# Sample attention of a hybrid decoder step: TensorE scores five samples of the selected branch and VectorE three, where each scored four

## The chip, the cores and the metric

The kernel runs on one core of a Trainium2 chip. The metric is device time in microseconds (us) of one launch. Profiled rows come from one execution of the kernel taken by the hardware profiler; their times are counted from the start of its span. PE is TensorE, PEld its weight loads, DVE is VectorE, ACT is ScalarE, POOL is GpSimd, SP is SyncE.

## The reference

One inference step of a hybrid decoder layer is computed for a prompt of 2048 rows and for eight samples of one new row each, with 2048 cached rows (16 pages of 128) and a window of the last 512. Four mixers work on the normalised rows, and an output projection puts them together. The change is inside the fourth mixer for the eight samples: sparse attention with four heads of width 64 and three branches, each with its own keys and values.

```python
def nsa_core(q, qpos, kc, vc, ks, vs, kw, vw, kpos, gates):
    s_c = jnp.einsum('nqhd,ncd->nqhc', q, kc) * scale          # compressed blocks
    p_c = masked_softmax(s_c, cvalid[None, :, None, :])
    o_c = jnp.einsum('nqhc,ncd->nqhd', p_c, vc)
    p_sel = block_importance(p_c.sum(axis=2), ns)
    _, idx = lax.top_k(score, n_sel)                           # 16 blocks of 64 rows
    ksel = jax.vmap(lambda k, t: k[t])(ks, tok)                # selected rows of the pages
    s_s = jnp.einsum('nqhd,nqkd->nqhk', q, ksel) * scale
    o_s = jnp.einsum('nqhk,nqkd->nqhd', masked_softmax(s_s, smask), vsel)
    s_w = jnp.einsum('nqhd,nkd->nqhk', q, kw) * scale          # window of 512 rows
    o_w = jnp.einsum('nqhk,nkd->nqhd', masked_softmax(s_w, wmask), vw)
    return gates[..., 0:1] * o_c + gates[..., 1:2] * o_s + gates[..., 2:3] * o_w
```

## The kernel before

The program is a row of stages with a barrier of all engines between them: `stage_prepare`, `stage_trunk` (projections and three mixers), `stage_gather`, `stage_choice`, `stage_attention` (the prompt's sparse attention), `stage_sample_attention`, `stage_output` (the output projection). Inside a stage each engine runs its own list, written out by hand, and semaphores join the lists. The change touches `stage_sample_attention` alone.

That stage scores all 16 pages of every sample and puts the choice of blocks in as a mask, so that the selected branch needs no gather. With 8 samples (`NS`), 16 pages (`PAGES`) and 4 heads (`H`) there are 512 columns of scores on 128 partitions. They are made in two ways:

- On TensorE, for samples 0 to `N0`-1. A batch is eight pages of one sample: `keys` (L2562) transposes them by 8 matmuls into PSUM, ScalarE copies the result out (`keys_out`, L2512), and `scores` (L2574) multiplies it with the queries of the sample by 4 matmuls into the bank `S_ps`. The list `batches` holds two such batches for a sample of the selected branch, and four batches of the window branch for two samples each (`W_ps`). TensorE does the keys of a batch, then the scores of the one ahead of it.
- On VectorE, for the last `ND` samples. TensorE spreads the queries of two samples over all partitions by a matmul with ones (L2614), ScalarE copies them to `wide_q` (L2517). `dots` then does a quarter of a sample, four pages: a product of 1024 columns (L2691) and a sum over the 64 of each head (L2693) into `part`.

VectorE's list runs the compressed branch and the choice of blocks with two quarters in between (`dots(0, 1)`, `dots(1, 2)`), then six quarters, `first_max(0)` of the window scores (L2696, which waits until semaphore `scd` has counted `WIN_DONE` batches), a quarter, `row_max(0)` (L2700), two, `subtract(0)` (L2705 to L2708), five, and `combine(0)` of the window branch (L2714 to L2723). On TensorE `pool_max(0)` (L2580) and `spread_max(0)` (L2584) stand between the last batches, then come the matmul that spreads the mask (L2647) and `pool_values(0)` (L2593, L2598), whose semaphore `av` lets `combine(0)` start. After it VectorE adds the mask to both kinds of scores (L2774 to L2777) and does the same softmax for the selected branch: `first_max(1)`, `pool_max(1)` and so on to `pool_values(1)` on TensorE and `combine(1)` on VectorE, which ends the stage.

Pages of samples 0, 1, 4 and 5 (`EARLY`) were loaded during the stage before. Those of samples 2, 3, 6 and 7 (`LATE`) are loaded in this stage by `fetch`, half of each sample's pages from SP's queue and half from POOL's, in the order 2, 6, 3, 7; each consumer waits for all pages of a sample.

Of the kernel before, what the change touches and what calls it, by code (L numbers as in the profile page):

```python
# [7 lines left out]
ALU = mybir.AluOpType  # L8
# [9 lines left out]
NS = 8  # L18
# [6 lines left out]
H, HD = 4, 64  # L25
PAST = 2048
PAGES = PAST // P
# [2384 lines left out]
def pages(k, n):  # L2412
    return k.early[:, EARLY.index(n)] if n in EARLY else k.late[:, LATE.index(n)]
# [17 lines left out]
def stage_sample_attention(nc, k, sem):  # L2431
# [4 lines left out]
    with ExitStack() as ctx:  # L2436
        def sb(name, shape, dt=F32):
            return ctx.enter_context(nc.sbuf_tensor(name, shape, dt))
        kT = sb("kT_s", [P, 4, 4 * P])
        k.late = sb("late_pages", [P, len(LATE), PAGES, P])  # L2440
        ND, N0 = 4, NS - 4
        spread_q, wide_q = sb("spread_q", [HD, ND, H, HD]), sb("wide_q", [P, ND, H, HD])
        prods, part = sb("prods", [P, 2, 4, H, HD]), sb("part_s", [P, ND, PAGES, H])

        win = k.tm[:, 0:11, :].rearrange("p t c -> p (t c)")[:, 0:NS * GW * P].rearrange("p (n g c) -> p n g c", n=NS, g=GW)
# [14 lines left out]
        prob = sb("prob_s", [P, NS * PAGES * H])  # L2460
# [4 lines left out]
        z = {n: sem("d_" + n) for n in names}  # L2465
# [3 lines left out]
        block = ctx.enter_context(nc.Block())  # L2469
        S_ps, W_ps, B_ps = k.ps[:, 0, :], k.ps[:, 1, :], k.ps[:, 2, :]  # L2470

        batches = ([("sel", n, b8) for n in (0, 1) for b8 in range(2)] + [("win", n, 0) for n in range(0, NS, 2)]
                   + [("sel", n, b8) for n in (2, 3) for b8 in range(2)])
        WIN_DONE = 4 + NS // 2
        NE = len(batches)

        def pages_of(e):
# [5 lines left out]
        def wait_pages(eng, n):  # L2483
            if n in EARLY:
                eng.wait_ge(early_in[n], 16 * PAGES)
            else:
                for landed in late_in[n]:
                    eng.wait_ge(landed, 16 * PAGES // 2)
# [6 lines left out]
        @block.sync  # L2495
        def _(sp):
            fetch(sp, 0)
            for i in range(NWO):
                load_w_out(k, sp, i, sem(f"w_out_in{i}"))
            for t in range(2):  # L2500
                load_y(k, sp, t, sem(f"first_y{t}"))

        @block.scalar
        def _(act):
            def load_win(n):
                act.dma_start(win[:, n], k.io["cache_win"][0, n].rearrange("(g p) s d -> p g (s d)", p=P)).then_inc(win_in[n], 16)

            def keys_out(e):
                act.wait_ge(z["ktr"], e + 1)
                if e >= 4:  # L2510
                    act.wait_ge(z["scd"], e - 3)
                nc.scalar.copy(kT[:, e % 4, :], k.ps[:, 3 + e % 2, :]).then_inc(z["kcp"], 1)  # L2512

            for half in range(2):
                load_win(half)
                act.wait_ge(z["wide"], half + 1)
                nc.scalar.copy(wide_q[:, 2 * half:2 * half + 2].rearrange("p n h d -> p (n h d)"), B_ps).then_inc(z["wide_cp"], 1)  # L2517
            keys_out(0)
            keys_out(1)
            load_win(2)  # L2520
            act.wait_ge(z["ex"], 1)
            nc.scalar.activation(pc[:, 0:M], k.ps[0:Q, 6, 0:M], ACT.Exp, scale=SCALE, bias=st[:, 1:2], accum_out=st[:, 2:3]).then_inc(z["ex"], 1)
            for e in range(2, NE):
                keys_out(e)
                for n in {2: (3,), 3: (4, 5), 4: (6,), 5: (7,)}.get(e, ()):
                    load_win(n)
                if e == NE - 2:
                    act.wait_ge(z["sub"], 1)
                    n = NS * GW * H
                    nc.scalar.activation(prob[:, 0:n], prob[:, 0:n], ACT.Exp, scale=SCALE)  # L2530
                    nc.scalar.activation(pnew[:, :], pnew[:, :], ACT.Exp, scale=SCALE).then_inc(z["exd2"], 1)
            act.wait_ge(z["sub"], 2)
            nc.scalar.activation(prob[:, :], prob[:, :], ACT.Exp, scale=SCALE)
            nc.scalar.activation(pnew[:, :], pnew[:, :], ACT.Exp, scale=SCALE).then_inc(z["exd2"], 1)
# [11 lines left out]
        def _(pe):  # L2546
            m = nc.tensor
            one = k.ones

            def keys(e):  # L2550
                kind = batches[e][0]
                if kind == "sel":
                    wait_pages(pe, batches[e][1])
                else:
                    for n in (batches[e][1], batches[e][1] + 1):
                        pe.wait_ge(win_in[n], 16)
                if e >= 2:
                    pe.wait_ge(z["kcp"], e - 1)
                for j, (n, g) in enumerate(pages_of(e)):
                    src = (pages(k, n) if kind == "sel" else win[:, n])[:, g:g + 2, 0:HD]  # L2560
                    for odd in range(2):
                        last = m.matmul(k.ps[odd * HD:(odd + 1) * HD, 3 + e % 2, j * P:(j + 1) * P], src[:, odd, :], k.ident[:, :],  # L2562
                                        start=True, stop=True)
                last.then_inc(z["ktr"], 1)

            def scores(e):
                pe.wait_ge(z["kcp"], e + 1)
                if e == 0:
                    pe.wait_ge(z["q_two"], 1)
                kind = batches[e][0]  # L2570
                bank, per = (S_ps, PAGES) if kind == "sel" else (W_ps, GW)
                for j, (n, g) in enumerate(pages_of(e)):
                    at = (n * per + g) * H
                    last = m.matmul(bank[:, at:at + 2 * H], kT[:, e % 4, j * P:(j + 1) * P],  # L2574
                                    q2[:, n, :, :].rearrange("p a h -> p (a h)"), start=True, stop=True)
                last.then_inc(z["scd"], 1)

            def pool_max(i):
                pe.wait_ge(z["rmx"], i + 1)
                m.transpose(k.ps[0:Q, 5, 0:P], cmax[:, :], k.ident[:, :]).then_inc(z["mt"], 1)  # L2580

            def spread_max(i):
                pe.wait_ge(z["dgd"], i + 1)
                m.matmul(k.ps[:, 6, 0:Q], one[0:Q, :], dg[:, :], start=True, stop=True).then_inc(z["mb"], 1)  # L2584
# [25 lines left out]
            for half in range(2):  # L2610
                pe.wait_ge(z["spread"], 1)
                if half:
                    pe.wait_ge(z["wide_cp"], 1)
                m.matmul(B_ps, one[0:HD, :], spread_q[:, 2 * half:2 * half + 2].rearrange("k n h d -> k (n h d)"),  # L2614
                         start=True, stop=True).then_inc(z["wide"], 1)
                keys(half)
            pe.wait_ge(z["csc"], 1)
            pe.wait_ge(z["sn"], 1)
# [16 lines left out]
            for e in range(4, NE):  # L2635
                keys(e)
                scores(e - 1)
                if e == WIN_DONE + 1:
                    pe.wait_ge(z["osum"], 1)
                    pool_max(0)  # L2640
                elif e == WIN_DONE + 2:
                    spread_max(0)
# [13 lines left out]
        def _(dve):  # L2656
            v = nc.vector
# [25 lines left out]
            def dots(first, upto):  # L2683
                for c in range(first, upto):
                    i, b4 = divmod(c, 4)
                    n = N0 + i
                    if b4 == 0:
                        wait_pages(dve, n)
                        dve.wait_ge(z["wide_cp"], i // 2 + 1)
                    at, tile = pages(k, n)[:, 4 * b4:4 * b4 + 4, 0:HD], prods[:, b4 % 2]  # L2690
                    link(v.tensor_tensor(tile, at.rearrange("p g (o d) -> p g o d", o=1).broadcast_to([P, 4, H, HD]),  # L2691
                                         wide_q[:, i].rearrange("p (o h) d -> p o h d", o=1).broadcast_to([P, 4, H, HD]), ALU.mult))
                    link(v.tensor_reduce(part[:, i, 4 * b4:4 * b4 + 4, :], tile, AX.X, ALU.add))  # L2693
# [65 lines left out]
                            gts[:, :, 0:12:3], ALU.mult).then_inc(z["osum"], 1)  # L2759
            w4 = W_ps[:, 0:NS * GW * H].rearrange("p (n g h) -> p n g h", n=NS, h=H)  # L2760
            s4 = prob[:, :].rearrange("p (n g h) -> p n g h", n=NS, h=H)
            dots(2, 8)
            dve.wait_ge(z["scd"], WIN_DONE)
            first_max(0, w4)
            dots(8, 9)
            row_max(0)
            dots(9, 11)
            subtract(0, 1, GW, w4)
            dots(11, 16)
            combine(0, 1)  # L2770
            dve.wait_ge(z["bias_mm"], 1)
            dve.wait_ge(z["scd"], NE)
            c = N0 * PAGES * H
            v.tensor_copy(prob[:, 0:c], B_ps[:, 0:c]).then_inc(z["added"], 1)  # L2774
            dve.wait_ge(z["added"], 1)
            v.tensor_tensor(prob[:, 0:c], S_ps[:, 0:c], prob[:, 0:c], ALU.add)
            v.tensor_tensor(prob[:, c:2 * c], B_ps[:, c:2 * c], part[:, :, :, :].rearrange("p n g h -> p (n g h)"), ALU.add).then_inc(z["added"], 1)  # L2777
            dve.wait_ge(z["added"], 2)
            first_max(1, s4)
            row_max(1)  # L2780
# [267 lines left out]
```

## Time and profile before

| what | us |
|---|---|
| median of three runs | 1891.44 |
| the three runs | 1893.71, 1890.17, 1891.44 |
| the profiled execution | 1891.73 |
| its span | 1890.1 |
| PE busy in it | 1720.7 (91%) |
| DVE busy in it | 1062.9 (56%) |

The stage of the change runs from about 1592.9 to 1687.6 us of the span; the output stage follows to the end. How to read the views: a timeline row is a group of like instructions on one engine with the start of the first, the time they cover, source line, operation, tiles, and in square brackets how long the engine was idle ahead and who ended that.
### The profile page before, as it was taken

The numbers are of one execution on the slowest core, as the hardware profiler recorded it, in microseconds if no ns is written. First come the engines' busy times: TensorE is split into PE (matmuls) and PEld (weight loads), VectorE is DVE, ScalarE is ACT, GpSimd is POOL, SyncE is SP. The second block draws the span as 40 slices with busy tenths as digits, with TensorE's granted clock in tenths as the row PEclk, the third lists the DMA queues.
The fourth block names the chain that finished last, engine by engine and source line by source line (L and its number), as shares of the span: only waits on it lengthen the run. The fifth ranks groups of instructions, "written<-read, shape, count | busy, mean of one in ns | idle before, by whom it ended". The sixth has DMA issues, their size and how long they took to land. (4 is left out here: it accounts for less than half of the span.)

```text
span 1890.1 us, 23426 instructions
## 1 busy us (share of the span) xinstructions
PE 1720.7 (91%) x8254; PEld 1260.7 (67%) x8254; DVE 1062.9 (56%) x2099; ACT 634.3 (34%) x1145; POOL 136.8 (7%) x238
## 2 busy tenths in 40 slices
PE   6599999999999999998588796789999999959998
PEld 1487877877787778774476694444455544858886
DVE  0368656875587558755158666555555551843332
ACT  3324435342534253324052462233333333111010
POOL 3111110000000000000132000000000001200000
PEclk9699999999999999999699755999999998559999
DMA  8456665454546464645372101010100001524431
GB/s 272 129 174 213 215 214 202 147 205 163 193 146 206 162 182 158 212 156 170 81 208 94 35 23 37 26 34 12 34 6 21 15 1 40 156 73 138 142 123 57
DMA packets 142834, 230.29 MB, mean 122 GB/s; under 512 B 14502, under 2 KB 95559, under 8 KB 142278
## 3 DMA queue, kind: packets, MB, share of 16 engines
q1 hardware_dynamic: 114627, 160.72, 27.1%
q0 software_dynamic: 16560, 54.86, 8.0%
q10 hardware_dynamic: 11531, 13.22, 2.3%
q8 instruction: 67, 1.10, 0.2%
q14 instruction: 49, 0.40, 0.1%
HBM read 175.01 MB, written 56.15 MB: 122 GB/s over the span
## 5 line engine op out<-in xcount | busy, mean ns | idle before, releaser
L662 PE MATMUL ps<-h_hi,w_hi 128*128 128x512 f32 x832 | 341.3, 410 | 0.2 <-DMA w_lo<-split_weights 0.2
L664 PE MATMUL ps<-h_lo,w_hi 128*128 128x512 f32 x832 | 326.6, 393 | 0.0
L663 PE MATMUL ps<-h_hi,w_lo 128*128 128x512 f32 x832 | 326.0, 392 | 0.0
L2320 ACT ACTIVATE pT<-ps 128x512 f32<-128x512 f32 x206 | 123.0, 597 | 271.6 <-PE ps L2245 173.4
L2258 PE MATMUL ps<-pT,values 128*65 128x512 f32 x412 | 213.5, 601 | 0.0
L2400 DVE TENSOR_REDUCE part_max<-ps 128x1 f32<-128x512 f32 (+3 forms) x272 | 142.6, 557 | 108.4 <-PE ps L2273 47.1
L1042 DVE SCALAR_TENSOR_TENSOR c_acc<-c_u,par,c_acc 128x512 f32<-128x512 f32 x240 | 180.2, 751 | 7.1
L662 PEld LDWEIGHTS ps<-h_hi,w_hi 128*128 128x128 f32 x832 | 157.4, 189 | 36.2 <-issue 6.3
L663 PEld LDWEIGHTS ps<-h_hi,w_lo 128*128 128x128 f32 x832 | 157.5, 189 | 35.6 <-issue 5.7
L664 PEld LDWEIGHTS ps<-h_lo,w_hi 128*128 128x128 f32 x832 | 157.0, 189 | 34.1
L2904 PE MATMUL ps<-w_out_hi,y_hi 128*128 128x512 f32 (+1 forms) x272 | 107.8, 396 | 10.4 <-DVE w_out_lo L2924 10.4
L2906 PE MATMUL ps<-w_out_hi,y_lo 128*128 128x512 f32 (+1 forms) x272 | 107.4, 395 | 0.0
L2905 PE MATMUL ps<-w_out_lo,y_hi 128*128 128x512 f32 (+1 forms) x272 | 107.4, 395 | 0.0
L2273 PE MATMUL ps<-keys_sel_masked,q_hi 96*128 96x512 f32 (+3 forms) x160 | 82.7, 579 | 6.0 <-DVE part_max L2400 5.9
L2937 DVE TENSOR_TENSOR y_out<-ps,gate_p 128x1024 f32<-128x1024 f32 x16 | 19.6, 1225 | 114.9 <-PE ps L2906 114.9
L2244 PE MATMUL ps<-q_hi,keys_sel_masked 98*128 98x512 f32 x136 | 76.0, 559 | 2.4 <-DVE q_hi L2357 2.4
L2258 PEld LDWEIGHTS ps<-pT,values 128*65 128x65 f32 x412 | 57.8, 140 | 27.4 <-issue 1.9
L1486 PE MATMUL ps<-raw,x_in 128*128 128x254 f32 (+1 forms) x320 | 73.0, 376 | 1.4 <-ACT raw L1597 1.4
L2904 PEld LDWEIGHTS ps<-w_out_hi,y_hi 128*128 128x128 f32 (+1 forms) x272 | 50.3, 185 | 24.8 <-issue 8.0
L2880 ACT CAST y_hi<-w_raw 128x768 fp32r<-128x768 f32 x16 | 13.4, 836 | 155.5 <-PE ps L2906 133.9
L2273 PE MATMUL ps<-keys_win_masked,q_hi 96*128 96x512 f32 (+3 forms) x112 | 47.8, 472 | 17.1 <-DVE q_both L2386 7.4
L1486 PEld LDWEIGHTS ps<-raw,x_in 128*128 128x128 f32 x320 | 57.3, 202 | 8.5 <-ACT raw L1597 2.2
(624 smaller groups left out, 2971.4 us busy)
## 6 DMA issues: line engine op xcount, KB each, us to landing
w_hi<-split_weights SPq DMA_DIRECT2D x78, 512.0 KB, 3.7
w_lo<-split_weights SPq DMA_DIRECT2D x78, 512.0 KB, 4.7
w_raw<-in_w_in SPq DMA_DIRECT2D x26, 512.0 KB, 4.6
split_weights<-w_hi POOLq DMA_DIRECT2D x26, 512.0 KB, 5.5
split_weights<-w_lo POOLq DMA_DIRECT2D x26, 512.0 KB, 6.3
x_in<-in_x_prompt SPq DMA_DIRECT2D x4, 2048.0 KB, 10.7
tm<-in_x_prompt SPq DMA_DIRECT2D x16, 512.0 KB, 4.5
out_y_prompt<-y_out SPq DMA_DIRECT2D x16, 512.0 KB, 2.9
```

Source lines behind the costliest of these rows:

```text
L662: m.matmul(out, w_hi[:, b, kk, :], hh[:, kk, :], start=(kk == 0), stop=False)
L663: m.matmul(out, w_lo[:, b, kk, :], hh[:, kk, :], start=False, stop=False)
L664: return m.matmul(out, w_hi[:, b, kk, :], hl[:, kk, :], start=False, stop=(kk == KT - 1))
L1042: ins = v.scalar_tensor_tensor(out=o, in0=u[:, q:q + GT], scalar=cw[q], in1=o, op0=ALU.mult, op1=ALU.add)
L1486: last = m.matmul(bank[:, 0:S, 0:M], w1[:, i, j, :], pair_columns(rawT[gi % 2])[:, i, 0:S, j % 8, j // 8:j // 8 + M], start=(j == 0), stop ...
L2258: m.matmul(k.ps[0:VW, 5 + b, :], k.va[:, t, b, :], pT[:, i % NPT].rearrange("p h q -> p (h q)"), start=first, stop=end).then_inc(z["pv_don ...
L2273: last = m.matmul(bank[:, 0:(b - a) * P], qhi[0:R, qb % 2, h * P:(h + 1) * P], hi[0:R, a * P:b * P], start=True, stop=not (low or end))
L2320: nc.scalar.activation(pT[:, n % NPT].rearrange("p h q -> p (h q)"), k.ps[:, n % NST, :], ACT.Exp, scale=SCALE).then_inc(z["exp_done"], 1)
L2400: v.tensor_reduce(c, k.ps[:, 3 + i % 2, 0:(b - a) * P], AX.X, ALU.max).then_inc(z["mu_read"], 1)
L2904: m.matmul(bank, hi, w_hi[:, i, c], start=(i == 0), stop=False)
L2905: m.matmul(bank, hi, w_lo[:, i, c], start=False, stop=False)
L2906: last = m.matmul(bank, lo, w_hi[:, i, c], start=False, stop=(i == KT - 1))
```

## The change

`ND` goes from 4 to 3 and `N0` from 4 to 5: sample 4 goes from VectorE's `dots` to TensorE's batches, where its two stand behind those of samples 0 and 1 and ahead of the window. `WIN_DONE` goes from 8 to 10, the number of batches from 12 to 14. The second spread matmul and its copy hold one sample, 256 columns, where they held two. VectorE's sixteen quarters become twelve, cut anew around the same steps: seven ahead of `first_max(0)`, then one, one and one. All that hangs on `NE` and `WIN_DONE` (which batch has ScalarE's window exponentials or TensorE's `pool_max(0)` behind it) moves by two.

```diff
-        ND, N0 = 4, NS - 4
+        ND, N0 = 3, NS - 3
-        batches = ([("sel", n, b8) for n in (0, 1) for b8 in range(2)] + [("win", n, 0) for n in range(0, NS, 2)]
+        batches = ([("sel", n, b8) for n in (0, 1, 4) for b8 in range(2)] + [("win", n, 0) for n in range(0, NS, 2)]
                    + [("sel", n, b8) for n in (2, 3) for b8 in range(2)])
-        WIN_DONE = 4 + NS // 2
+        WIN_DONE = 6 + NS // 2
-                nc.scalar.copy(wide_q[:, 2 * half:2 * half + 2].rearrange("p n h d -> p (n h d)"), B_ps).then_inc(z["wide_cp"], 1)
+                q = wide_q[:, 2 * half:min(2 * half + 2, ND)].rearrange("p n h d -> p (n h d)")
+                nc.scalar.copy(q, B_ps[:, 0:q.shape[1]]).then_inc(z["wide_cp"], 1)
-                m.matmul(B_ps, one[0:HD, :], spread_q[:, 2 * half:2 * half + 2].rearrange("k n h d -> k (n h d)"),
-                         start=True, stop=True).then_inc(z["wide"], 1)
+                q = spread_q[:, 2 * half:min(2 * half + 2, ND)].rearrange("k n h d -> k (n h d)")
+                m.matmul(B_ps[:, 0:q.shape[1]], one[0:HD, :], q, start=True, stop=True).then_inc(z["wide"], 1)
-            dots(2, 8)
+            dots(2, 9)
             dve.wait_ge(z["scd"], WIN_DONE)
             first_max(0, w4)
-            dots(8, 9)
+            dots(9, 10)
             row_max(0)
-            dots(9, 11)
+            dots(10, 11)
             subtract(0, 1, GW, w4)
-            dots(11, 16)
+            dots(11, 12)
             combine(0, 1)
```

In the order of instructions, names are output<-inputs; a row with x8 stands for eight alike. On PE, behind the compressed branch's values (`pcT_s`, `vc`), where the keys of the window (`tm`) began; before:

```order
L2574 MATMUL ps<-q_pairs,kT_s 128x8 x4
L2633 MATMUL ps<-pcT_s,vc 64x4 x8
L2562 MATMUL ps<-ident,tm 64x128 x8
L2574 MATMUL ps<-q_pairs,kT_s 128x8 x4
L2562 MATMUL ps<-ident,tm 64x128 x8
```

And now:

```order
L2575 MATMUL ps<-q_pairs,kT_s 128x8 x4
L2634 MATMUL ps<-pcT_s,vc 64x4 x8
L2563 MATMUL ps<-ident,early_pages 64x128 x8
L2575 MATMUL ps<-q_pairs,kT_s 128x8 x4
L2563 MATMUL ps<-ident,early_pages 64x128 x8
L2575 MATMUL ps<-q_pairs,kT_s 128x8 x4
L2563 MATMUL ps<-ident,tm 64x128 x8
```

Two keys steps on sample 4's early pages, each with a scores step, stand ahead of the window's first keys, and everything of the window on PE comes behind them.

On DVE, around the window's `first_max(0)` (`cmax`), the last quarter ahead of it and the first behind it; before:

```order
L2691 TENSOR_TENSOR prods<-early_pages,wide_q 128x1024
L2693 TENSOR_REDUCE part_s<-prods 128x16
L2696 TENSOR_REDUCE cmax<-ps 128x32
L2691 TENSOR_TENSOR prods<-late_pages,wide_q 128x1024
L2693 TENSOR_REDUCE part_s<-prods 128x16
L2700 TENSOR_REDUCE st_s<-ps 32x1
```

And now:

```order
L2692 TENSOR_TENSOR prods<-late_pages,wide_q 128x1024
L2694 TENSOR_REDUCE part_s<-prods 128x16
L2697 TENSOR_REDUCE cmax<-ps 128x32
L2692 TENSOR_TENSOR prods<-late_pages,wide_q 128x1024
L2694 TENSOR_REDUCE part_s<-prods 128x16
L2701 TENSOR_REDUCE st_s<-ps 32x1
```

Quarters of late pages now stand ahead of `first_max(0)`: four of sample 6 and the first of sample 7.

On DVE, behind `combine(0)`, where the mask is added to the scores of both kinds; before:

```order
L2723 TENSOR_TENSOR o_sum<-o_sum,o_b 64x32
L2774 COPY prob_s<-ps 128x256
L2776 TENSOR_TENSOR prob_s<-ps,prob_s 128x256
L2777 TENSOR_TENSOR prob_s<-ps,part_s 128x256
L2696 TENSOR_REDUCE cmax<-prob_s 128x32
```

And now:

```order
L2724 TENSOR_TENSOR o_sum<-o_sum,o_b 64x32
L2775 COPY prob_s<-ps 128x320
L2777 TENSOR_TENSOR prob_s<-ps,prob_s 128x320
L2778 TENSOR_TENSOR prob_s<-ps,part_s 128x192
L2697 TENSOR_REDUCE cmax<-prob_s 128x32
```

TensorE's share takes 64 columns more and VectorE's 64 fewer; the three steps stay.

## Rows read from the trace of the kernel before

**Rows 1.** Busy us of each engine in stretches, granted clock, DMA share, GB/s

```profile
core 0: us, PE busy (x) PEld busy (x) DVE busy (x) ACT busy (x) POOL busy (x), PEclk, DMA share, GB/s
1560.00:1592.00 32.00, 29.14 (x99) 13.77 (x97) 4.65 (x16) 12.74 (x22) 0.00 (x0) 1.00 0.00 1
1594.00:1656.00 62.00, 62.00 (x407) 52.05 (x408) 44.15 (x72) 8.86 (x18) 17.19 (x32) 0.50 0.50 149
```

**Rows 2.** Timeline of PE in the sample stage: start, us, line, tiles

```profile
1601.20 2.07 PE L2614 MATMUL ps<-spread_q,ones 64*128 64x512 f32 x2
1603.21 1.97 PE L2562 MATMUL ps<-ident,early_pages 128*64 128x128 f32 x16
...
1605.44 0.69 PE L2621 MATMUL ps<-prod_s,ones 64*128 64x64 f32 x2
1606.06 1.87 PE L2574 MATMUL ps<-q_pairs,kT_s 128*128 128x8 f32 x8
...
1621.56 1.98 PE L2562 MATMUL ps<-ident,tm 128*64 128x128 f32 x16
...
1625.27 1.98 PE L2562 MATMUL ps<-ident,tm 128*64 128x128 f32 x16
...
1640.05 0.37 PE L2580 MATMUL ps<-ident,cmax 128*32 128x128 f32 x1
...
1652.74 3.63 PE L2598 MATMUL ps<-prob_s,tm 128*64 128x4 f32 x63
1663.64 0.37 PE L2580 MATMUL ps<-ident,cmax 128*32 128x128 f32 x1 [7.26 <-DVE cmax L2696]
...
1680.83 3.63 PE L2598 MATMUL ps<-prob_s,late_pages 128*64 128x4 f32 x63
```

**Rows 3.** Timeline of DVE in the sample stage

```profile
1618.16 1.21 DVE L2691 TENSOR_TENSOR prods<-early_pages,wide_q 128x1024 f32<-128x1024 f32 x1
...
1620.66 1.23 DVE L2691 TENSOR_TENSOR prods<-early_pages,wide_q 128x1024 f32<-128x1024 f32 x1
...
1636.59 0.29 DVE L2696 TENSOR_REDUCE cmax<-ps 128x32 f32<-128x128 f32 x1 [3.40 <-PE ps L2574]
...
1657.84 1.22 DVE L2693 TENSOR_REDUCE part_s<-prods 128x16 f32<-128x1024 f32 x1
1659.09 0.18 DVE L2714 TENSOR_TENSOR o_b<-pnew,newT_s 64x32 f32<-64x32 f32 x1
...
1665.54 0.69 DVE L2707 TENSOR_TENSOR prob_s<-prob_s,M_b 128x512 f32<-128x512 f32 x1
...
1684.52 0.18 DVE L2714 TENSOR_TENSOR o_b<-pnew,newT_s 64x32 f32<-64x32 f32 x1 [18.18 <-PE ps L2598]
```

**Rows 4.** The tile part_s, its writers and its reader on DVE

```profile
L2777 DVE TENSOR_TENSOR prob_s<-ps,part_s x1: 414/414/414, 1662.0 to 1662.0; 128x256 f32<-128x256 f32 x1
```

**Rows 5.** Timeline of POOL, late pages 16 and 32 of its queue; tile late_pages

```profile
1612.39 0.54 POOL L2419 DMA_DIRECT2D late_pages<-in_cache_kv  x1 [0.62 <-issue]
...
1630.85 0.54 POOL L2419 DMA_DIRECT2D late_pages<-in_cache_kv  x1 [0.62 <-issue]
...
DMA to landing us min/median/max: 1.8/2.2/5.6
```

**Rows 6.** Output stage: stretches as in Rows 1, and PE's timeline

```profile
1698.30:1701.70 3.40, 1.42 (x5) 0.90 (x6) 2.67 (x3) 2.36 (x3) 0.00 (x0) 1.00 1.02 400
1701.70:1705.10 3.40, 3.40 (x9) 2.02 (x8) 3.17 (x4) 1.81 (x3) 0.00 (x0) 0.50 0.72 292
...
1703.94 0.64 PE L2904 MATMUL ps<-w_out_hi,y_hi 128*128 128x512 f32 x1
1704.38 0.63 PE L2905 MATMUL ps<-w_out_lo,y_hi 128*128 128x512 f32 x1
...
1706.12 0.39 PE L2905 MATMUL ps<-w_out_lo,y_hi 128*128 128x512 f32 x1
1706.35 0.39 PE L2906 MATMUL ps<-w_out_hi,y_lo 128*128 128x512 f32 x1
```

More of the change, by code:

```diff
@@ L2776, in _ @@
             v.tensor_tensor(prob[:, 0:c], S_ps[:, 0:c], prob[:, 0:c], ALU.add)
-            v.tensor_tensor(prob[:, c:2 * c], B_ps[:, c:2 * c], part[:, :, :, :].rearrange("p n g h -> p (n g h)"), ALU.add).then_inc(z["added"], 1)
+            v.tensor_tensor(prob[:, c:NS * PAGES * H], B_ps[:, c:NS * PAGES * H], part[:, :, :, :].rearrange("p n g h -> p (n g h)"), ALU.add).then_inc(z["added"], 1)
             dve.wait_ge(z["added"], 2)
```

## The prediction

> **What bounds the kernel now.** I read the stretches first, then PE's timeline of the sample stage, then DVE's. The stage starts at about 1593 us. From 1594 to 1656 PE is busy 62.00 of 62.00 us and DVE 44.15 [rows 1], so PE has no gap into which work could go. Every us added to its list ahead of 1656 pushes back what follows on PE. The clock matters for the price: the granted clock was 1.00 until 1592 and is 0.50 (1.2 GHz) in this stretch [rows 1].
>
> The two engines meet at `combine(0)`, the first step of DVE that needs `pool_values(0)`. PE's last matmul of that ends at 1652.74 + 3.63 = 1656.37 [rows 2]. DVE ends its last quarter at 1657.84 + 1.22 = 1659.06 and starts `combine(0)` at 1659.09 without waiting [rows 3]. So today DVE is the late one, by 1659.09 - 1656.37 = 2.72 us. From there to the end of the stage it is one chain in which DVE and PE take turns: PE sits idle 7.26 us until `first_max(1)` [rows 2], then DVE waits 18.18 us for `pool_values(1)` [rows 3]. The barrier and the output stage hang on its end. A shift of `combine(0)` is therefore a shift of the end.
>
> **The change part by part.**
>
> *VectorE gives up four quarters.* A quarter is a product and a sum; from one product to the next is 1620.66 - 1618.16 = 2.50 us [rows 3], so 10.0 us leave DVE. What that can bring is not 10.0 but the 2.72 us by which DVE is later than PE at `combine(0)`. The rest becomes waiting on DVE, since `combine(0)` cannot start ahead of PE's values.
>
> *TensorE gets two batches.* A batch is keys and scores; from the keys of one to the keys of the next is 1625.27 - 1621.56 = 3.71 us [rows 2]. The early pages that the new batches read are of the same shapes as the window tiles, and their keys matmul covers 1.97 us against 1.98 [rows 2]. Two batches are 7.42 us, all on PE's unbroken stretch and ahead of the window.
>
> *The second spread matmul halves.* At 512 columns it takes 1603.21 - 1601.20 = 2.01 us. The nearest row with the same 64x128 weights, of 64 columns, takes 1606.06 - 1605.44 = 0.62 us [rows 2]. On the line between these, 256 columns take 0.62 + 1.39 x 192 / 448 = 1.22 us, a gain of 0.79. If the time were proportional, 1.00 us would go. I take 0.8, because the 64-column row shows that a part of the time does not depend on the columns, and keep 0.8 to 1.0 for the range. ScalarE's copy behind it gets shorter too, as does DVE's building of `spread_q` (one instruction of four goes); nothing waits for either, since PE has keys of the first batches to do meanwhile.
>
> *The meeting moves.* PE reaches the end of `pool_values(0)` at 1656.37 + 7.42 - 0.8 = 1662.99, and at the second `combine`, where DVE waits for PE, it starts at 1684.52, 0.06 us behind the last matmul's end at 1680.83 + 3.63 [rows 2, 3]. So `combine(0)` comes at 1663.05. Against 1659.09 it is 3.96 us later. The gain on DVE (2.72) is in this: 7.42 - 0.8 - 2.72 = 3.9, and 0.06 for the signal. For DVE to be the late one it would need to lose 8 us somewhere.
>
> *The mask is added in other widths.* DVE's instruction of 512 columns takes 0.69 us [rows 3], one of 256 takes 0.414 [rows 4], so 0.0011 us a column. Copy and first addition grow by 64 columns, 0.07 each; the second addition shrinks by as much. Sum +0.07, on the chain.
>
> *Waits that move.* DVE's `dots(2, 9)` now holds all of sample 6 and a quarter of sample 7 ahead of `first_max(0)`. Sample 6 is the second on each queue; POOL issues its last page at 1612.39 [rows 5], while its first quarter would start at about 1618.2 - 0.8 + 2 x 2.5 = 1622.4: no wait. Sample 7's last page is issued at 1630.85 [rows 5], its first quarter would start at about 1632.4. With the longest landing of these pages, 5.6 us, it waits until 1637.0 at the latest and ends by 1639.5. What is queued behind it on DVE is `first_max(0)`, and that must wait for the window scores in any case: `first_max(0)` starts today when PE releases it, at 1636.59 [rows 3], and then at 6.6 more, 1643.2. The wait costs nothing, with 3.7 us to spare. Later steps are in the same order on PE and DVE; `row_max(0)` and `subtract(0)` come when PE has made what they need, and with one quarter after each DVE is ahead of PE. ScalarE's window exponentials then come in time for keys 13. All that at nothing; PE covers it.
>
> Sum: 7.42 - 0.8 - 2.72 + 0.06 + 0.07 = **+4.0 us**, with bounds 3.8 to 4.1 from the spread matmul and the reading of starts. The profiled execution took 1891.73 us, span and 1.6 us around it; the sum makes 1895.7 of it. It lies 0.29 above the median of the runs, so on the median the forecast is **1895.4 us**. That is 0.21% slower. About 0.2%, 3.8 us, is what a measurement of this kernel can tell from no change, so the forecast stands right on that line; the three runs differ by 3.5 us among themselves.
>
> **The rivals.**
>
> *The output stage gives part of it back: 1893.8, not slower by the bound.* In the output stage the granted clock goes up, falls to 0.50 between 1701.7 and 1705.1 after a stretch in which PE was busy only 1.42 of 3.40 us, and goes up again [rows 6]. In the low spell a matmul step is 1704.38 - 1703.94 = 0.44 us, at 1.00 it is 0.23 [rows 6]; the spell of 3.4 us costs 3.4 x (1 - 0.23 / 0.44) = 1.6 us, and PE runs unbroken from there to the end. A stage that starts 4 us later meets the steps of the clock elsewhere. If the spell is spared, 2.4 us remain, and that is within 0.2%. It decides once more than 0.2 us is given back. For it: the runs' own spread. Against: what makes PE wait, the loads of `w_out`, moves with the stage. By the same price a second spell gives 1897.0.
>
> *The clock comes up in the sample stage: 1871 to 1879, faster.* If the two added batches lifted the clock where they stand, at about 1618, PE's 38 us to 1656 and the added 6.6 would shrink to as little as half, some 22 us. PE would be through at about 1640, and DVE would be late again: `first_max(0)` behind sample 7's quarter at some 1637 to 1639.5, then three quarters of 2.5 and about 1.2 us of steps, `combine(0)` at about 1647, 12 us earlier than now. If the clock held, `pool_values(1)`, 18 us, would lose up to 8 more. Against it stands the row: 62 us with PE busy throughout at 0.50 [rows 1]. The Trainium skill, "TensorE: Matmul & The Clock Gate", section "What's actually happening", says that sustained activity of the array releases its throttle, so by it this stage would long be at full clock. The trace does not agree for matmuls as narrow as these, and the added ones are of the same kind.
>
> *Sample 7's pages are late: 1896 to 1899, slower.* A quarter (2.5) and `first_max(0)` (0.3) stand between the landing and PE's `pool_max(0)`, which PE reaches at 1640.05 [rows 2] + 6.6 = 1646.7. So PE waits if the pages land after 1643.9, 12.5 us behind the end of the last issue (1631.4) instead of the 5.6 of the longest [rows 5]. A landing of 13 to 16 us would add 0.5 to 3.5.
>
> *The batches are not PE's own time: 1888 to 1891, not slower.* If PE's unbroken row of matmuls hid waits (for ScalarE's copies, say), two batches more could cost less than their step. It decides at (2.72 + 0.8) / 2 = 1.76 us a batch, less than half of 3.71; the gain would end at -3.5. The steps speak against it: keys after keys in even 3.71 us, no idle in brackets.
>
> **How the numbers follow.** The forecast as worked out gets 0.70; with its own spread of about 1 us from run to run it comes out above the 0.2% line in 0.42 and below in 0.28. A spared spell of the low clock gets 0.14, a second one 0.06, late pages 0.05, the clock in the sample stage 0.03, hidden waits 0.02. Slower by over 0.2%: 0.42 + 0.06 + 0.05 = 0.53. Within 0.2%: 0.28 + 0.14 = 0.42. Faster: 0.05. The range leaves out the two fast rivals (0.05) and the ends of the others: 1893.2, below the spared spell by the spread of a run, to 1897.4, above the second spell.
>
> **What would show it.** Right: PE without a gap from 1594 to about 1663; seven DVE quarters, then DVE idle for several us ahead of the window's `first_max(0)`, which starts at about 1643.2; a new wait of DVE of some 8 us ahead of `combine(0)`, released by PE's L2599, at about 1663.0; PE's idle time ahead of `pool_max(1)` down from 7.26 to about 4.7 us. Each step of the tail the same length as now, 4 us later. Wrong: a granted clock over 0.50 in the sample stage, PE idle for pages or for `first_max(0)`, `combine(0)` starting with no wait, or a step between keys other than 3.71.

## The result and the profile after

The changed kernel takes 1898.11 us (median of 11 runs, 1894.13 to 1904.37), the kernel before 1893.16 (11 runs, 1889.99 to 1894.78). The medians differ by 4.95 us, slower; the ratio estimated from all runs is 1.0030, 95% interval 1.0019 to 1.0040. The forecast was slower by 4.0 us, 1895.4 us, in a range from 1893.2 to 1897.4. The direction holds, the time lies outside the range.

The profiled execution of after took 1900.17 us, 8.4 more than that of before. Not all of it is the change's. The stretches of the two traces, before (the first fence) and after, hold the prompt attention, the sample stage and the output stage, each from TensorE's first instruction of it to that of the next, or to the end (columns as in rows 1; the second number is the length):

```profile
1158.60:1592.90 434.30, 397.99 (x1540) 205.50 (x1540) 228.28 (x541) 150.52 (x253) 0.00 (x0) 0.96 0.07 19
1592.90:1692.40 99.50, 81.58 (x707) 70.80 (x707) 58.93 (x116) 13.37 (x25) 18.50 (x36) 0.50 0.33 99
1692.40:1890.10 197.70, 190.06 (x816) 150.35 (x816) 67.97 (x72) 22.62 (x37) 10.74 (x13) 0.97 0.36 124
```

```profile
1156.90:1596.20 439.30, 401.58 (x1524) 207.76 (x1540) 228.29 (x541) 150.58 (x253) 0.00 (x0) 0.95 0.07 19
1596.20:1699.70 103.50, 88.13 (x754) 77.50 (x754) 48.83 (x107) 14.40 (x27) 18.56 (x36) 0.50 0.32 95
1699.70:1898.60 198.90, 190.81 (x816) 151.46 (x816) 68.03 (x72) 22.68 (x37) 10.77 (x13) 0.96 0.36 123
```

The sample stage goes from 99.5 to 103.5, the 4.0 us of the sum. Taken from the starts of the first rows to 0.01 us, everything ahead of the prompt attention is 1.8 shorter, the prompt attention 5.1 longer, though its instructions are the same (some records of PE are missing from the second trace; its 1540 weight loads are there), and the output stage 1.1 longer: -1.8 + 5.1 + 4.0 + 1.1 = 8.4.

Inside the sample stage the timeline of DVE answers to [rows 3]; the stage begins 3.31 us later here (1596.25 against 1592.94 for PE's first instruction):

```profile
1633.15 1.22 DVE L2692 TENSOR_TENSOR prods<-late_pages,wide_q 128x1024 f32<-128x1024 f32 x1
...
1639.09 1.23 DVE L2692 TENSOR_TENSOR prods<-late_pages,wide_q 128x1024 f32<-128x1024 f32 x1 [3.46 <-DMA late_pages<-in_cache_kv]
...
1646.46 0.29 DVE L2697 TENSOR_REDUCE cmax<-ps 128x32 f32<-128x128 f32 x1 [4.88 <-PE ps L2575]
...
1654.67 0.19 DVE L2706 TENSOR_TENSOR M_b<-ps,snew 128x32 f32<-128x32 f32 x1 [1.35 <-PE ps L2585]
...
1666.37 0.18 DVE L2715 TENSOR_TENSOR o_b<-pnew,newT_s 64x32 f32<-64x32 f32 x1 [8.69 <-PE ps L2599]
```

DVE waits for sample 7's pages, then 4.88 us for the window's scores, 1.35 for the spread maximum, and 8.69 for `pool_values(0)`. On PE, answering to [rows 2]:

```profile
1604.50 1.22 PE L2616 MATMUL ps<-spread_q,ones 64*128 64x256 f32 x2
1605.65 1.97 PE L2563 MATMUL ps<-ident,early_pages 128*64 128x128 f32 x16
...
1624.00 1.98 PE L2563 MATMUL ps<-ident,early_pages 128*64 128x128 f32 x16
...
1627.72 1.98 PE L2563 MATMUL ps<-ident,tm 128*64 128x128 f32 x16
...
1662.61 3.63 PE L2599 MATMUL ps<-prob_s,tm 128*64 128x4 f32 x63
1670.99 0.37 PE L2581 MATMUL ps<-ident,cmax 128*32 128x128 f32 x1 [4.74 <-DVE cmax L2697]
```

Behind the stage's first row no row of PE up to 1662.61 has an idle time in brackets; the next idle time is 4.74 us where it was 7.26.

### The profile page after: what moved, and what is told of

Its sections match the earlier page's. It is cut to its first block and busy times, and to the rows that moved or that the text cites. A ratio compares the mean times of both kernels' runs of the same rounds, so it can differ in the third digit from the quotient of the medians.

```text
span 1898.6 us, 23487 instructions
## 1 busy us (share of the span) xinstructions
PE 1729.5 (91%) x8270; PEld 1270.9 (67%) x8302; DVE 1052.9 (55%) x2090; ACT 635.7 (33%) x1147; POOL 137.3 (7%) x238
## 5 line engine op out<-in xcount | busy, mean ns | idle before, releaser
L2906 PE MATMUL ps<-w_out_lo,y_hi 128*128 128x512 f32 (+1 forms) x272 | 107.8, 396 | 0.0
```

The costliest lines, as they stand in the source:

```text
L2906: m.matmul(bank, hi, w_lo[:, i, c], start=False, stop=False)
```

## The experiments

Each kernel's trace gives the lengths of the same three stretches, in us. The output stage begins at a granted clock of 0.50; "rise" is how long after PE's first matmul of the stage the clock went to 1.00. Some 3.4 us later it falls again, and the low spell is the time that it then stays at 0.50. "Taken up" is how long after that fall PE's last wait of over 0.5 us for a piece of `w_out` ended (negative: ahead of the fall). "To before" is between medians of runs on one chip; the ratio is estimated from all runs.

| kernel | prompt attention | sample stage | output stage | rise | low spell | taken up | to before | ratio, 95% interval |
|---|---|---|---|---|---|---|---|---|
| before | 434.3 | 99.45 | 197.8 | 5.9 | 3.4 | -0.5 | | |
| before_again | 436.8 | 99.45 | 197.5 | 5.4 | 3.4 | -0.1 | +0.3 | 1.0001, 0.9992 to 1.0010 |
| after | 439.4 | 103.49 | 198.8 | 4.7 | 6.8 | 0.8 | +4.95 | 1.0030, 1.0019 to 1.0040 |
| after_again | 434.3 | 103.50 | 197.4 | 5.1 | 3.4 | 0.4 | +3.1 | 1.0016, 1.0007 to 1.0025 |
| after_third | 437.2 | 103.48 | 198.8 | 4.7 | 6.8 | 0.6 | +6.15 | 1.0028, 1.0017 to 1.0039 |
| after_six_quarters_less | 435.6 | 103.42 | 198.6 | 4.4 | 6.8 | 1.05 | +4.1 | 1.0019, 1.0010 to 1.0028 |
| after_mask_later | 433.9 | 101.58 | 197.2 | 3.7 | 3.4 | -0.2 | +1.7 | 1.0009, 1.0001 to 1.0018 |
| before_two_batches_more | 436.9 | 106.86 | 197.1 | 4.7 | 3.4 | 0.5 | +8.1 | 1.0046, 1.0029 to 1.0062 |
| before_quarters_earlier | 437.2 | 96.86 | 198.8 | 4.6 | 6.8 | 0.8 | -1.8 | 0.9992, 0.9983 to 1.0001 |
| before_both | 437.1 | 95.74 | 197.8 | 5.7 | 3.4 | -0.4 | -3.6 | 0.9981, 0.9973 to 0.9990 |
| after_four_steps_more | 436.7 | 104.37 | 196.9 | 3.7 | 3.4 | -0.2 | +4.2 | 1.0022, 1.0013 to 1.0031 |
| before_six_steps_more | 436.9 | 100.76 | 197.2 | 4.05 | 3.4 | -0.3 | +2.05 | 1.0014, 1.0005 to 1.0023 |
| before_four_steps_more | 439.4 | 100.30 | 198.7 | 4.5 | 6.8 | 0.9 | +1.3 | 1.0007, 0.9997 to 1.0016 |

**The same kernels again** (edit: none).

> The kernel before once more, as a measure of what two equal programs differ by. The stages are measured in its trace: from the first TensorE instruction of the prompt attention to that of the sample stage (434.3 us in the profile of before, 439.3 in that of after), from there to the first of the output stage (99.5 and 103.5), and from there to the end (197.8 and 198.9). Theory A (the change costs 4.0 us in its own stage, all else is the clock's chance): the sample stage takes 99.5 within 0.1; the prompt attention anything from 433 to 440, independent of the program. Theory B (the changed program also slows the stages around its own): the prompt attention takes about 434 again, within 1 us, and the time agrees with before within 1 us.

> The changed kernel once more. Theory A: the sample stage takes 103.5 within 0.1 us; the prompt attention, whose instructions are the same as before, takes some other length than the 439.3 of the first profile, anything from 433 to 440; the difference of the times to before is 4 us plus what chance leaves, 2 to 6 us. Theory B: the prompt attention takes about 439 again, and the time is 5 us or more above before.

> The changed kernel a third time. The first comparison gave 4.95 us between the medians, the second 3.1; the sample stage took 4.0 more in every trace. Theory A: the stage takes 103.5 again, the medians differ by 4 us give or take 2, and in the single runs the time goes with the time spent at the low clock. Theory B (the changed program adds 1 to 2 us outside its stage): the three comparisons together lie clearly above 4.0.

The kernel before against itself came out at 1.0001. The changed kernel's sample stage took 103.5 in every trace. The prompt attention took 434.3 and 436.8 in the two traces of before, 439.4, 434.3 and 437.2 in the three of after: it does not go with the program, which speaks against theory B there. The medians differ by 4.95, 3.1 and 6.15 us, 4.7 in the mean. That is above 4.0, but not clearly: 4.0 us are a ratio of 1.0021, and all three intervals hold it. So it is not shown that the changed program adds time outside its stage, nor that it does not; the output stages of 198.8 in two of the three are taken up below.

**What sets the combine step after the change.**

```diff
@@ after_mask_later: TensorE, in place of the mask ahead of the values
+            pool_values(0, GW, lambda n, g: win[:, n, g, HD:P])
             pe.wait_ge(z["wide_cp"], 2)
             ... (the two mask matmuls, as before)
             last.then_inc(z["bias_mm"], 1)
-            pool_values(0, GW, lambda n, g: win[:, n, g, HD:P])
@@ after_six_quarters_less: VectorE, zeros in the place of what it leaves out
+            link(v.memset(part[:, :, :, :], 0.0))
             ... (as before)
-            dots(2, 9)
+            dots(2, 6)
             ... (the steps between stay)
-            dots(9, 10)
-            dots(10, 11)
-            dots(11, 12)
```

> After, with the two matmuls that spread the mask (1.9 us on TensorE) put behind the window's values instead of ahead of them, where VectorE is busy for 2.1 us with the combine step. Theory A (TensorE's unbroken list sets the start of the combine step): the combine step starts 1.9 us earlier after the stage's start than in after, and the sample stage takes 101.6 instead of 103.5. Rival (VectorE, or the pages that it waits for, sets it): 103.5, no change.

> After, with six of VectorE's twelve quarters left out (two of sample 6 and all of sample 7; zeros stand in their place), 15 us of VectorE's work and its wait for sample 7's pages. Theory A (TensorE's list alone sets the stage): the sample stage takes 103.5 as in after, VectorE only waits longer. Rival (VectorE's quarters or the wait for the late pages still matter after the change): shorter, down to 98.

Moving 1.9 us off TensorE's list ahead of the values shortened the stage by 1.9 (103.49 - 101.58); taking 15 us off VectorE's left it within 0.1. On DVE's timeline the combine step waits for PE in both. In after_mask_later (first row) it comes 68.2 us behind the stage's start instead of 70.1; in after_six_quarters_less (second row) it comes at 70.05 and only waits longer, 11.08 us against 8.69 in after:

```profile
1659.28 0.18 DVE L2715 TENSOR_TENSOR o_b<-pnew,newT_s 64x32 f32<-64x32 f32 x1 [6.79 <-PE ps L2599]
...
1661.90 0.18 DVE L2715 TENSOR_TENSOR o_b<-pnew,newT_s 64x32 f32<-64x32 f32 x1 [11.08 <-PE ps L2599]
```

That settles it for the changed kernel: TensorE's list sets the stage, and neither VectorE's work nor sample 7's pages matter.

**The price of the batches.**

```diff
@@ before_two_batches_more
-        batches = ([("sel", n, b8) for n in (0, 1) for b8 in range(2)] + ...
+        batches = ([("sel", n, b8) for n in (0, 1, 4) for b8 in range(2)] + ...
-        WIN_DONE = 4 + NS // 2
+        WIN_DONE = 6 + NS // 2
```

> The kernel before, whose VectorE still does four samples, while TensorE scores sample 4 as well, two batches more at the place where after has them; their result is not used. It measures the batches by themselves. Theory A: 3.71 us each. VectorE's first maximum, row maximum and what follows come 7.4 us later with the same quarters behind them, and the sample stage takes 106.9 instead of 99.5. Rival (batches cost less than their step, because TensorE's list holds hidden waits): under 105.

106.9 as expected: two batches of 3.71 us, with no wait hidden in them. The difference of the medians, 8.1, rests on four runs.

**Where the kernel before had room.**

```diff
@@ before_quarters_earlier, and before_both with the mask moved as in after_mask_later
-            dots(2, 8)
+            dots(2, 9)
             dve.wait_ge(z["scd"], WIN_DONE)
             first_max(0, w4)
-            dots(8, 9)
+            dots(9, 11)
             row_max(0)
-            dots(9, 11)
+            dots(11, 12)
             subtract(0, 1, GW, w4)
-            dots(11, 16)
+            dots(12, 16)
```

> The kernel before with VectorE's quarters in the order of before_both (seven, two, one, four around the window's steps), but with the mask left ahead of the window's values on TensorE. Theory A: VectorE is ready for the combine step 3.7 us earlier, but TensorE's values end 2.7 us before the old start, so that 2.7 of the 3.7 come through and the sample stage takes 96.8 instead of 99.5. Rival: as in before_both 95.8 (the mask's place does nothing), or 99.5 (the order of the quarters does nothing).

> The kernel before (four samples each) with two changes of order: VectorE does seven quarters ahead of the window's first maximum instead of six, two behind it instead of one, one instead of two, and four at last instead of five; and TensorE spreads the mask behind the window's values. Theory A (at four samples each VectorE is the late one, by 2.7 us, and sat idle 3.4 and 1.3 us ahead of two steps): VectorE's idle time shrinks by 3.7 us, TensorE is through 1.9 us earlier, so that the combine step starts 3.7 us earlier and the sample stage takes 95.8 instead of 99.5; the time is 0.2% below before. Rival (the idle time of VectorE was needed by what it waits for, so that it comes back at the next step): 98 to 99.5.

Both stages came out to 0.1 us. With the quarters alone 2.6 us come through, and DVE is ready early: its combine step waits 1.16 us for PE. With the mask moved too it is 3.7. In before DVE sat idle 3.40 us ahead of the first maximum [rows 3] and 1.26 us ahead of the row maximum. The row of that in before, and the combine step of before_quarters_earlier:

```profile
1640.53 0.28 DVE L2700 TENSOR_REDUCE st_s<-ps 32x1 f32<-32x128 f32 x1 [1.26 <-PE ps L2580]
```

```profile
1656.62 0.18 DVE L2714 TENSOR_TENSOR o_b<-pnew,newT_s 64x32 f32<-64x32 f32 x1 [1.16 <-PE ps L2598]
```

On DVE's timeline of before_both the first of these waits has shrunk to 0.89, and the row maximum and the combine step follow with no wait:

```profile
1637.27 0.29 DVE L2696 TENSOR_REDUCE cmax<-ps 128x32 f32<-128x128 f32 x1 [0.89 <-PE ps L2574]
...
1642.49 0.28 DVE L2700 TENSOR_REDUCE st_s<-ps 32x1 f32<-32x128 f32 x1
...
1656.06 0.18 DVE L2714 TENSOR_TENSOR o_b<-pnew,newT_s 64x32 f32<-64x32 f32 x1
```

before_both beats both kernels: 1888.79 us, ratio 0.9981 (0.9973 to 0.9990). So VectorE's lateness goes away while it keeps its four samples: the waits on its way were enough to cause it.

**The output stage.** In after the granted clock rises when PE has begun the output stage, falls at 1707.8 while PE waits for pieces of `w_out`, and stays low until 1714.7; in after_again it stays low from 1701.8 to 1705.2, as it did in before [rows 6]. The stretches of after (first fence) and of after_again:

```profile
1704.40:1707.80 3.40, 1.46 (x5) 0.56 (x4) 1.67 (x2) 2.24 (x3) 0.00 (x0) 1.00 1.01 383
1707.80:1714.70 6.90, 6.06 (x14) 4.48 (x15) 4.44 (x5) 2.88 (x4) 0.83 (x1) 0.51 0.65 242
```

```profile
1698.30:1701.80 3.50, 1.28 (x4) 0.48 (x3) 2.17 (x2) 2.39 (x3) 0.00 (x0) 0.99 1.02 397
1701.80:1705.20 3.40, 3.07 (x7) 2.16 (x8) 3.28 (x4) 2.38 (x4) 0.00 (x0) 0.50 0.98 399
```

PE's timeline tells what it did around the fall. In after its last long wait ended 0.8 us behind the fall, at 1708.64; in after_again 0.4 us behind it, at 1702.13:

```profile
1706.65 0.50 PE L2905 MATMUL ps<-w_out_hi,y_hi 128*128 128x512 f32 x1 [1.75 <-DVE w_out_lo L2925]
...
1708.64 0.79 PE L2905 MATMUL ps<-w_out_hi,y_hi 128*128 128x512 f32 x1 [1.02 <-DVE w_out_lo L2925]
```

```profile
1700.20 0.50 PE L2905 MATMUL ps<-w_out_hi,y_hi 128*128 128x512 f32 x1 [1.60 <-DVE w_out_lo L2925]
...
1702.13 0.79 PE L2905 MATMUL ps<-w_out_hi,y_hi 128*128 128x512 f32 x1 [0.95 <-DVE w_out_lo L2925]
```

Over the traces of the table the five long spells are those in which the last wait of over 0.5 us ended 0.6 to 1.05 us behind the fall; in the others it ended 0.5 us behind it or earlier. This sorting hangs on leaving out short waits: in after_mask_later and before_six_steps_more the same wait was only 0.36 and 0.27 us, it ended 1.66 and 1.35 us behind the fall, and the spell was short. The rise sorts the traces with no such choice and one exception: it came 4.4 to 4.7 us into the output stage in the five with a long spell, and 3.7 to 4.05 or 5.1 to 5.9 us into it in all others but before_two_batches_more (4.7). A long spell goes with an output stage of 198.6 to 198.8, a short one with 196.9 to 197.8. This gives a theory C: the length of the sample stage sets where the output stage starts against the clock's rises and falls, since the clock's last fall comes with the sample stage's start (0.4 to 1.4 us ahead of PE's first instruction in all traces). To test it, the sample stage was lengthened by small steps of VectorE behind its last combine step:

```diff
             combine(1, 0)
+            for _ in range(4):          # 6 in before_six_steps_more
+                link(v.tensor_tensor(o_b[:, :], o_b[:, :], l_b[:, :], ALU.mult))
```

> After, with four small steps more on VectorE behind the last combine step (a product of 64x32 into a tile that is read no more, 0.22 us each), which lengthen the sample stage by 0.9 us and do nothing else. Theory C (the length of the sample stage sets where the output stage starts between the steps of TensorE's clock; in three of four traces of the changed kernel the low spell in the output stage lasts 6.8 instead of 3.4 us, and the stage 198.7 instead of 197.5): the sample stage takes 104.4, the low spell lasts 3.4 us again and the output stage 197.2, so that the time is not above that of after, about 4 us over before. Rival (length alone): 0.9 us above after, 5.8 us over before, with output stages of 198.7 as often as in after.

> The kernel before, with six such steps in the same place, 1.3 us more of sample stage. Theory C: the sample stage takes 100.8, TensorE takes up its unbroken run in the output stage 0.6 us or more after the clock's fall, the low spell lasts 6.8 us and the output stage 198.7 instead of 197.6: 2.4 us over before, more than was put in. Rival (length alone): 1.3 us over before, output stage 197.6.

> The kernel before with four small steps more behind the last combine step, 0.8 us of sample stage; with six steps (100.8 us) TensorE took up its work in the output stage 1.35 us after the clock's fall and the low spell was 3.4 us, while the spells of 6.8 us stood with 0.6 to 1.1 us. Theory C, narrowed: the sample stage takes 100.3, TensorE takes up its unbroken run some 0.6 to 1 us after the fall, the low spell lasts 6.8 us and the output stage 198.7 in most runs: 2.0 us over before. Rival (length alone): 0.8 us over before, output stage 197.2 to 197.8.

With four steps more after has the short spell and 196.9, and is no slower than after was on the whole (+4.2 against +4.95, +3.1 and +6.15). Before with six steps missed the expectation: the spell in its trace is short. The expectation had asked for work taken up 0.6 us or more behind the fall, with no upper end; it was 1.35 us (1702.91 - 1701.56), after a wait of 0.27:

```profile
1702.91 0.80 PE L2906 MATMUL ps<-w_out_hi,y_hi 128*128 128x512 f32 x1 [0.27 <-DVE w_out_lo L2926]
```

```profile
1701.60:1705.00 3.40, 3.13 (x8) 1.86 (x7) 3.24 (x3) 2.91 (x4) 0.00 (x0) 0.50 1.02 418
1705.00:1710.00 5.00, 5.00 (x22) 3.80 (x22) 1.64 (x3) 0.22 (x1) 0.83 (x1) 1.00 0.46 154
```

Before with four steps, whose expectation was narrowed after that, has the long one, 198.7, taken up 0.9 us behind the fall:

```profile
1701.30:1704.70 3.40, 1.56 (x6) 0.64 (x4) 1.54 (x2) 2.21 (x3) 0.00 (x0) 1.00 1.00 382
1704.70:1711.60 6.90, 5.93 (x14) 4.36 (x15) 4.57 (x5) 3.02 (x4) 0.83 (x1) 0.51 0.65 245
```

So 0.85 us more of sample stage brought the long spell to the kernel before, 1.3 us more did not, in one trace each. The times do not tell as much: +4.2 for after with four steps (about 4 or 5.8), +2.05 for six steps (2.4 or 1.3) and +1.3 for four (2.0 or 0.8) have intervals that hold both theories. How often each program meets the long spell stays open, and with it how much of the difference between the medians it makes.

## Why the prediction was wrong, point by point

The time lies 2.7 us above the forecast (1898.11 - 1895.4). 1.7 of this is the base on which the sum was put (1893.16 - 1891.44), and 0.95 is by how much the difference of the medians exceeds the sum. What the prediction said of the sample stage holds.

- **What bounds the stage: right.** PE is unbroken and sets the combine step; after_mask_later and after_six_quarters_less show it from both sides.
- **The two batches: right.** 7.42 us forecast; keys to keys 1627.72 - 1624.00 = 3.72, and 106.9 - 99.5 = 7.4 where they are added alone.
- **The halved spread matmul: right to 0.1.** 1605.65 - 1604.50 = 1.15 us instead of 2.01, a gain of 0.86; 0.8 was taken, on the line between 64 and 512 columns, and proportion would have given 1.0.
- **The meeting: right.** `combine(0)` comes 1666.37 - 1596.25 = 70.12 us behind the stage's start, where it was 1659.09 - 1592.94 = 66.15: 3.97 later, 3.96 forecast. That it fits to 0.01 is luck: the halved matmul gave 0.06 us more than taken, and the values' end is followed by 0.13 us (1666.37 - 1662.61 - 3.63) where 0.06 was put.
- **The wider mask: right.** The stage is 4.04 us longer and the combine step 3.97 later, which leaves the 0.07 of the sum.
- **The waits at nothing: right.** Sample 7's pages held DVE for 3.46 us, and 4.88 us of waiting for the window followed.
- **The sum for the stage: right.** 4.0, in the three traces of the changed kernel (103.48 to 103.50).
- **The step that failed is "each step of the tail the same length as now".** The output stage was costed at no change. Its low spell lasted 6.8 us instead of 3.4 in three of the four traces with a sample stage of 103.4 to 103.5 us, and the output stage 198.6 to 198.8 us, where the two traces of before have 197.8 and 197.5; in after_again it was 197.4. The second spell stood among the rivals, priced at 1897.0, but with a chance of 0.06 and as mere mirror of the spared one, which had 0.14. The argument there was that the loads of `w_out` move with the stage. They do: the last long wait ended 8.7 to 8.9 us into the output stage in all these traces. But the clock's rise does not keep its distance. It came 105.4 and 104.9 us behind the sample stage's start in the traces of before and 107.8 to 108.6 in the four others, some 3 us later where the stage is 4 us longer, so that it came 4.4 to 5.1 us into the output stage instead of 5.4 to 5.9. What it was worth in the medians is not shown; the 0.95 us above the sum are within the uncertainty of a comparison, about 2 us.
- **The base was mis-sized: 1.7 us, the larger part of the miss.** The forecast was put on a median of three runs, 1891.44, although they differ by 3.5 us among themselves. Eleven runs gave 1893.16, and the further comparisons of the same kernel 1892.2 to 1893.1 with 17 to 35 runs. That the median of those three lay low was chance, and the upper end of the range, 1897.4, was set by the second spell and held no room for it. Against 1893.16 the sum would have read 1897.2, inside the range; the 0.95 us alone, on the old base, would have stayed inside as well.
- **The profile's 8.4 us.** More than half of it, 5.1, is prompt attention, where the change is not. That stretch varied from 433.9 to 439.4 over all traces, whichever program.
- **The rivals.** The clock did not come up in the sample stage (0.50 throughout, PE 88.13 us busy of 103.5), so the trace again does not agree with the rule cited from the Trainium skill ("TensorE: Matmul & The Clock Gate", "What's actually happening") for the matmuls of this stage. Pages were not late by enough, and the batches hid no waits.

## What to carry to other kernels

Before work is moved from the engine that is late to one that is never idle, look at whether the late one waited on the way: here 4.7 us of VectorE's waits (3.40 + 1.26, around the window's steps) stood ahead of the meeting, two changes of order made the stage 3.7 us shorter, and the move of a sample could only turn the lateness over to the other engine. A move is worth at most the lateness (2.7 us), however much work it takes away (10.0), and costs all that it adds to an unbroken list. Where an effect is 0.2%, take the stage's own length from the trace (here good to 0.1 us) and do not lean on a median of three runs.

## What was not expected of the hardware

The same prompt attention, instruction for instruction, took between 433.9 and 439.4 us from trace to trace. In its course the granted clock goes to 0.50 for 3.4 us two to five times. With two such falls it took 433.9 to 434.3, with three 435.6, with four 436.7 to 437.2, with five 439.4 in both traces. One fall is thus worth some 1.7 us ((439.4 - 434.3) / 3). The first of the five in after, with the stretch ahead of it, in which PE was busy 1.67 of 3.41 us:

```profile
1189.02:1192.43 3.41, 1.67 (x10) 0.84 (x8) 2.33 (x8) 0.80 (x2) 0.00 (x0) 1.00 0.00 0
1192.43:1195.85 3.42, 3.00 (x6) 1.42 (x6) 0.27 (x1) 1.21 (x2) 0.00 (x0) 0.50 0.00 0
```

Over the 11 runs of after, the span goes with the mean granted clock, from 0.911 and 0.912 in the two shortest (1892.6 and 1893.4 us) to 0.907 in the longest (1902.8 us). In the eight runs of after_third it hardly does: the shortest (1893.6 us) and the longest (1898.1) both have 0.909. Two or three falls more or less would be enough for most of the spread between runs of one kernel; that they make it is not shown, since only one run of each kernel has a trace.
